# Second-layer w2 read in runs of 8 KB, its row pairs matched by a two-column turn of the gated products

## The chip, the cores and the metric

The kernel runs on one core of one Trainium2 chip. The metric is the device time of one execution in microseconds; the time before is the median of three runs, 2357.94 us (2357.77 to 2363.57). All arithmetic is in float32.

## The reference

Two layers of a diffusion backbone over 256 latent tokens and 256 context tokens of width 1024. Each layer has a token mixer (a gated linear attention and a neighbourhood attention, side by side) and then a mixture of experts, which is where the change lies. Cut to that part:

```python
for l in range(DEPTH):                       # DEPTH = 2
    ctx_out = l < DEPTH - 1
    ... mixer: x = x + mx[:, 2] * yx, the same for ctx in the first layer
    hx = rmsnorm(x, norm2_w[l]) * (1.0 + mx[:, 4]) + mx[:, 3]
    if ctx_out:                              # first layer: 512 tokens
        y = moe_ffn(concat(hx, hc), w_router, b_router, w1[l], w3[l], w2[l])
    else:                                    # second layer: 256 tokens
        y = moe_ffn(hx, w_router, b_router, w1[l], w3[l], w2[l])
    x = x + mx[:, 5] * y
return rmsnorm(x, final_norm_w)

def moe_ffn(h, ...):
    ... each token picks 2 of 16 experts; tokens are gathered by expert into padded blocks
    y = (silu(xb @ w1[e]) * (xb @ w3[e])) @ w2[e]      # w1, w3, w2: 1024 x 1024 each
    ... y weighted and added back to its tokens
```

## The kernel before

**Experts.** After the router, each of the 16 experts has one or more blocks of 32 tokens (BLK = 32). The number of blocks is known only on the chip: every engine reads it from a table (blocks) and loops over an expert's blocks. In the second layer there are 22 blocks, and all 16 experts have at least one. So all 192 MB of the layer's w1, w3 and w2 are read, whatever the tokens chose.

**Loading.** SyncE (SP) issues the weights. w1 and w3 of an expert come as four transfers of 2 MB (load_half), in which a partition reads 16 KB in one run. w2 is one transfer of 4 MB (load_expert, L435): partition p takes the rows k*128 + p for k = 0 to 7, so its runs are single rows of 1024 floats, 4 KB. There are two buffers for each of the three. In the loop at L495 to L507 SyncE waits until the gate_up of the last block of expert e is done (gu_ps) and then issues w1 and w3 of expert e + 2; then it waits until the down of that block is done (y_ps) and issues w2 of expert e + 2. After the last one it brings the aside-laid tokens back (L507).

**One block (expert_block).** TensorE (PE) works in four groups of 32 partitions at once: group q holds the 32 tokens for the columns 256q to 256q + 255 of the hidden layer. gate_up (L817) is done in two halves of 128 columns for each group, and each half gives gate and up side by side. ScalarE (ACT) takes the silu of the gate (L1111), VectorE (DVE) multiplies it with the up part into hblk (L1442). turn_hidden turns 128 x 128 of hblk (through turn, L516), and ScalarE copies the half out (L1115 for the first, L1119 for the second) to hbT. There the hidden feature k*128 + p stands in partition p, column group k; the first half gives all even k and the second all odd ones. down (L826) multiplies it with w2, over k = 0 to 7. The turn of the first half stands in the middle of the second gate_up. Down starts with k = 0, 2, 4, then come the second half's turn and that of the next block's tokens (turn_block), then k = 6, and k = 1, 3, 5, 7 after a wait for the second half's copy (hT_sb). ScalarE loads the next tokens (next_tokens, L1101) between the second silu and the second copy. VectorE copies the output out (L1447), and GpSimd (POOL) stores it and brings the tokens of later blocks (L1530, L1525).

**Matmul counts.** A float32 matmul shows as two MATMUL instructions in the trace, so the 12 matmuls of k = 0, 2, 4 are "x24", a whole down is x64 and a whole gate_up x128. A turn is one instruction.

After the last block the outputs are gathered, weighted and added (L1572, L1456 on), then come the final norm and the store. The first layer's expert stage has the same code and 39 blocks.

Of the kernel before, what the change touches and what calls it, by code (L numbers as in the profile page):

```python
# [19 lines left out]
P = 128  # L20
D = 1024
KT = D // P
# [14 lines left out]
BLK = 32  # L37
MAXB = TOK * 2 // BLK + NE
SLOTS = 4
XROWS = (MAXB + 2 * SLOTS) * BLK  # L40
YROWS = (MAXB + SLOTS) * BLK
RPAD = 128
# [3 lines left out]
ACT = mybir.ActivationFunctionType  # L46
# [78 lines left out]
def build(nc, x, c, ctx, c_ctx, w_ada, b_ada, norm1_w, norm2_w, w_in, w_gk_up, b_gk, gla_norm_w, rpb,  # L125
# [5 lines left out]
    with ExitStack() as cm:  # L131
# [48 lines left out]
        W2s = [[U[:, u:u + 2, :].rearrange("p a n -> p (a n)") for u in (2 - HOME[l], HOME[l])] for l in range(DEPTH)]  # L180
# [4 lines left out]
        hblk = E[:, 512:768]  # L185
        hbT = E[:, 768:1024].rearrange("p (c q s) -> p c q s", c=2, q=4)
        hbT_flat = E[:, 768:1024]
# [15 lines left out]
        ident = K[:, 0:128]  # L203
# [28 lines left out]
        ps = cm.enter_context(nc.psum_tensor("ps", [P, 8, 512], F32))  # L232
# [101 lines left out]
        def arrived(l, e, which, part=0):  # L334

            return w_in_sbuf[l][2 * (which + 3 * part) + e % 2], 16 * (e // 2 + 1)
# [66 lines left out]
        def _(sp):  # L403
# [18 lines left out]
            def load_half(l, e, which, part):  # L422

                cols = slice(part * KT // 2 * D, (part + 1) * KT // 2 * D)
                sp.dma_start(WG[e % 2][:, which, cols],  # L425
                             (w1, w3)[which][l, e].rearrange("(p k) n -> p (k n)", k=KT)[:, cols]).then_inc(arrived(l, e, which, part)[0], 16)

            def load_expert(l, e, which):

                src, half = (w1, w3, w2)[which][l, e], e % 2  # L430
                if which < 2:
                    for part in range(2):
                        load_half(l, e, which, part)
                else:
                    sp.dma_start(W2s[l][half].rearrange("p (k n) -> p k n", k=KT),  # L435
                                 src.rearrange("(k p) n -> p k n", p=P)).then_inc(arrived(l, e, which)[0], 16)
# [77 lines left out]
        def _(pe):  # L514
            def turn(dst, src, n=P):
                return nc.tensor.transpose(dst, src, ident[0:n, 0:n])  # L516
# [166 lines left out]
            for l in range(DEPTH):  # L683
# [146 lines left out]
                def turn_hidden(b, half):  # L830

                    pe.wait_ge(m["h_sb"], 2 * b + half + 1 + AHEAD["h_sb"])
                    turn(ps[:, (3, 6)[half], 0:P], hblk[:, half * P:half * P + P]).then_inc(m["hT_ps"], 1)

                def expert_block(b, e):

                    pe.wait_ge(m["xT_sb"], b + 1)
                    pe.wait_ge(*arrived(l, e, 0))
                    pe.wait_ge(*arrived(l, e, 1))
                    pe.wait_ge(m["h_sb"], 2 * b + 1)  # L840
                    for k in range(KT):
                        if k == KT // 2:
                            pe.wait_ge(*arrived(l, e, 0, 1))
                            pe.wait_ge(*arrived(l, e, 1, 1))
                        mm = gate_up(e, 0, k)
                    mm.then_inc(m["gu_ps"], 1)
                    pe.wait_ge(m["h_sb"], 2 * b + 2)
                    for k in range(KT):
                        if k == KT // 2:
                            turn_hidden(b, 0)  # L850
                        mm = gate_up(e, 1, k)
                    mm.then_inc(m["gu_ps"], 1)
                    pe.wait_ge(*arrived(l, e, 2))
                    pe.wait_ge(m["y_sb"], b + 1)
                    pe.wait_ge(m["hT_sb"], 2 * b + 1)
                    for k in (0, 2, 4):
                        down(e, k)
                    turn_hidden(b, 1)
                    turn_block(b + 1)
                    down(e, 6)  # L860
                    pe.wait_ge(m["hT_sb"], 2 * b + 2)
                    for k in (1, 3, 5, 7):
                        mm = down(e, k)
                    mm.then_inc(m["y_ps"], 1)
# [34 lines left out]
        def _(act):  # L899
# [99 lines left out]
            for l in range(DEPTH):  # L999
# [106 lines left out]
                with act.Fori(0, total) as b:  # L1106
                    load_table(7, ACT.Silu)
                    for half in range(2):
                        act.wait_ge(m["gu_ps"], 2 * b + (half + 1))
                        act.wait_ge(m["h_sb"], 2 * b + (half + 1))  # L1110
                        nc.scalar.activation(silu_g[:, half * P:half * P + P], ps[:, 1 + half, 0:P], ACT.Silu).then_inc(m["silu"], 1)  # L1111
                        if half == 0:
                            act.wait_ge(m["y_ps"], b + 1)
                            act.wait_ge(m["hT_ps"], 2 * b + 3)
                            nc.scalar.activation(hbT_flat[:, 0:P], ps[:, 3, 0:P], ACT.Copy).then_inc(m["hT_sb"], 1)  # L1115
                    act.wait_ge(m["xT_ps"], b + 1)
                    next_tokens(b + 1)
                    act.wait_ge(m["hT_ps"], 2 * b + 4)
                    nc.scalar.activation(hbT_flat[:, P:2 * P], ps[:, 6, 0:P], ACT.Copy).then_inc(m["hT_sb"], 1)  # L1119
                act.drain().then_inc(m["x_cur"], SLOTS)  # L1120
                meet(act, met_at(l, "experts"))
                for i in range(NQ):
# [506 lines left out]
```

## Time and profile before

| | |
|---|---|
| median of three runs | 2357.94 us |
| lowest, highest | 2357.77, 2363.57 us |
| the profiled execution's own time | 2356.35 us |
| its span (first to last instruction shown) | 2354.8 us |
| TensorE busy in the span | 1961.6 us (83%) |
| mean granted TensorE clock | 0.916 of full |
| read from memory, written | 558.88 MB, 36.85 MB |
| DMA queue of SyncE (q1) | 117492 packets, 501.72 MB, 54.8% of 16 engines' span |

The rows are read thus. Times of a row count in microseconds from the start of the span. An instruction group has its engine, line, operation, "output<-inputs", shapes and count. A time in square brackets is how long the engine stood idle ahead of the row, with what ended it. "SPq" rows are DMA issues by SyncE. The time of an issue is long when its queue is full. The tile ps is the accumulation memory, in_w the expert weights, expert_block holds hblk and hbT, token_block the tokens to be turned. The share of the DMA engines is the mean over 16 of them and can come out a little over 1.

### The profile page before, as it was taken

How to read it: one execution, taken by the hardware profiler on the slowest of the kernel's cores; microseconds unless marked ns; L12 is line 12 of the kernel's file. 1: busy time of each engine (PE TensorE's matmuls, PEld its weight loads, DVE VectorE, ACT ScalarE, POOL GpSimd, SP SyncE). 2: the span in 40 equal slices, each digit the busy share in tenths (PEclk: the TensorE clock that was granted, in tenths of full speed). 3: DMA queues.
4: the chain of work that ended last, by engine and by line, in shares of the span. 5: the costliest groups of instructions: out<-in, count | busy, mean ns of one | idle time of the engine just before them, and what ended most of it. 6: DMA issues, size and time to landing. Idle time of an engine off the chain costs nothing.

```text
span 2354.8 us, 42332 instructions
## 1 busy us (share of the span) xinstructions
PE 1961.6 (83%) x17514; PEld 1071.8 (46%) x17514; DVE 461.8 (20%) x1186; ACT 524.4 (22%) x1066; POOL 312.1 (13%) x607
## 2 busy tenths in 40 slices
PE   5999999999996899997787399999997757845662
PEld 3444455544444455554443244455786324422331
DVE  3113333310023011110000511334213000000002
ACT  3043333300003222221111205334202111101111
POOL 0110000000001333332222200000000312211112
PEclk9999999999996999999999599999998879977776
DMA  9975211132346499899997755121575999999981
GB/s 324 350 276 196 82 64 36 36 125 72 125 178 247 179 404 403 340 405 409 410 411 294 219 186 200 51 72 36 197 303 197 385 413 408 410 413 417 416 330 67
DMA packets 163817, 593.82 MB, mean 252 GB/s; under 512 B 33628, under 2 KB 36116, under 8 KB 147060
## 3 DMA queue, kind: packets, MB, share of 16 engines
q1 hardware_dynamic: 117492, 501.72, 54.8%
q0 software_dynamic: 25408, 48.43, 5.9%
q10 hardware_dynamic: 20800, 41.94, 5.0%
q8 instruction: 95, 1.56, 0.3%
q14 instruction: 22, 0.18, 0.0%
HBM read 558.88 MB, written 36.85 MB: 253 GB/s over the span
## 4 chain that ended last, share of the span: by engine, by line
PE 60%; DMA 26%; SPq 6%; DVE 3%; issue 2%; ACT 2%; POOL 1%; DVEq 0%; POOLq 0%; ACTq 0%
DMA units<-in_w 21%; PE ps L534 19%; PE ps L537 14%; PE ps L817 9%; SPq L425 5%; PE ps L826 5%; PE ps L516 3%; DMA units<-in_w_ada 2%; PE ps L546 2%; PE ps L640 2%; PE ps L657 1%; PE ps L590 1%; PE ps L581 1%; PE ps L611 1%; ACT units L989 1%
## 5 line engine op out<-in xcount | busy, mean ns | idle before, releaser
L817 PE MATMUL ps<-units,expert_block 128*32 128x256 f32 x7808 | 485.5, 402 | 129.7 <-DMA units<-in_w 116.7
L534 PE MATMUL ps<-units 128*128 128x512 f32 (+1 forms) x1408 | 475.1, 499 | 14.8 <-ACT units L989 8.2
L817 PEld LDWEIGHTS ps<-units,expert_block 128*32 128x32 f32 x7808 | 260.0, 115 | 327.0 <-issue 188.1
L537 PE MATMUL ps<-units 128*128 128x512 f32 x800 | 368.9, 600 | 0.0
L534 PEld LDWEIGHTS ps<-units 128*128 128x128 f32 x1408 | 268.0, 191 | 219.7 <-issue 194.3
L826 PE MATMUL ps<-units,expert_block 128*32 128x256 f32 x3904 | 264.4, 416 | 88.7 <-DMA units<-in_w 88.7
L1530 POOL DMA_DIRECT2D expert_out<-output_blocks x256 | 126.9, 496 | 711.3 <-DVE output_blocks L1447 672.3
L537 PEld LDWEIGHTS ps<-units 128*128 128x128 f32 x800 | 143.4, 190 | 159.9 <-issue 157.6
L826 PEld LDWEIGHTS ps<-units,expert_block 128*32 128x32 f32 x3904 | 125.5, 118 | 197.0 <-DMA units<-in_w 99.7
L1518 POOL DMA_INDIRECT dispatched<-units,choice_slots x12 | 11.6, 963 | 1082.3 <-DVE choice_slots L1424 1079.2
L1442 DVE TENSOR_TENSOR expert_block<-expert_block,ps 128x128 f32<-128x128 f32 x122 | 35.1, 287 | 590.2 <-ACT expert_block L1111 590.2
L1525 POOL DMA_DIRECT2D token_blocks<-dispatched x288 | 142.8, 499 | 60.7 <-issue 32.5
L1111 ACT ACTIVATE expert_block<-ps 128x128 f32<-128x128 f32 x122 | 33.7, 277 | 519.6 <-PE ps L817 519.6
L516 PE MATMUL ps<-constants,units 128*128 128x128 f32 x498 | 80.3, 303 | 76.7 <-DVE units L1457 55.5
L516 PEld LDWEIGHTS ps<-constants,units 128*128 128x128 f32 x498 | 64.6, 156 | 120.7 <-issue 93.7
L971 ACT ACT_TABLE_LOAD x68 | 87.2, 1283 | 61.6 <-POOLq L1537 58.2
L927 ACT ACTIVATE units<-ps 128x512 f32<-128x512 f32 (+1 forms) x32 | 15.7, 490 | 246.9 <-PE ps L534 246.9
L1444 DVE COPY expert_block<-ps 128x256 f32<-128x256 f32 x61 | 25.9, 424 | 192.5 <-PE ps L516 192.5
L546 PE MATMUL ps<-units,silu_c 128*32 128x128 f32 x1536 | 49.9, 286 | 14.3 <-DMA units<-in_w_ada 12.6
L546 PEld LDWEIGHTS ps<-units,silu_c 128*32 128x32 f32 x1536 | 43.8, 115 | 30.9 <-issue 26.9
L1119 ACT ACTIVATE expert_block<-ps 128x128 f32<-128x128 f32 x61 | 16.9, 277 | 173.5 <-PE ps L516 173.5
L1447 DVE COPY output_blocks<-ps 128x256 f32 x61 | 25.9, 424 | 137.7 <-PE ps L826 137.7
(173 smaller groups left out, 1294.7 us busy)
## 6 DMA issues: line engine op xcount, KB each, us to landing
units<-in_w SPq DMA_DIRECT2D x128, 2048.0 KB, 25.7
units<-in_w SPq DMA_DIRECT2D x32, 4096.0 KB, 41.3
units<-in_w_in SPq DMA_DIRECT2D x26, 2048.0 KB, 9.1
units<-in_w_ada ACTq DMA_DIRECT2D x20, 2048.0 KB, 11.3
token_blocks<-dispatched POOLq DMA_DIRECT2D x288, 32.0 KB, 6.2
units<-in_w_ada SPq DMA_DIRECT2D x4, 2048.0 KB, 18.2
units<-in_w_bo_gla SPq DMA_DIRECT2D x4, 2048.0 KB, 8.5
units<-in_w_out SPq DMA_DIRECT2D x4, 2048.0 KB, 7.9
```

Source lines behind the costliest of these rows:

```text
L425: sp.dma_start(WG[e % 2][:, which, cols], (w1, w3)[which][l, e].rearrange("(p k) n -> p (k n)", k=KT)[:, cols]).then_inc(arrived(l, e, whi ...
L516: return nc.tensor.transpose(dst, src, ident[0:n, 0:n])
L534: mm = nc.tensor.matmul(ps[:, i, 0:N], w[:, k, i * P:(i + 1) * P], src[:, k, 0:N], start=(k == 0), stop=(k == kk - 1), skip_group_check=True)
L537: mm = nc.tensor.matmul(ps[:, BANK[cix, i], :], hTs[l][:, k, i * P:(i + 1) * P], w[:, k, :], start=(k == 0), stop=(k == kk - 1), skip_grou ...
L546: mm = nc.tensor.matmul(dst[32 * j:32 * j + 32, :], csil[:, k, :], w[:, k, j * P:(j + 1) * P], start=(k == 0), stop=(k == KT - 1), skip_gr ...
L640: nc.tensor.matmul(b, gt[t0:t0 + CH, d, 3, (cc // 2) * P:(cc // 2 + 1) * P], V[t0:t0 + CH, cc // 2, h * DV:(h + 1) * DV], start=True, stop ...
L817: mm = nc.tensor.matmul(ps[32 * q:32 * q + 32, 1 + half, 0:2 * P].rearrange("s (w n) -> s w n", w=2), xbT[:, k % 2, k // 2, :], WG[e % 2][ ...
L826: mm = nc.tensor.matmul(ps[32 * q:32 * q + 32, 4, 0:256], hbT[:, k % 2, k // 2, :], W2s[l][e % 2][:, c0:c0 + 256], start=(k == 0), stop=(k ...
L971: nc.scalar.activation(warm[:, j:j + 1], epst[0:1, :], function)
L1442: nc.vector.tensor_tensor(hblk[:, cols], silu_g[:, cols], ps[:, 1 + half, P:2 * P], ALU.mult).then_inc(m["h_sb"], 1)
L1525: pool.dma_start(xblk[32 * q:32 * q + 32, 256 * s:256 * s + 256], xbuf[bass.ds(b * BLK, BLK), 256 * q:256 * q + 256]).then_inc(x_landed[l] ...
L1530: pool.dma_start(ybuf[bass.ds(b * BLK, BLK), 256 * q:256 * q + 256], yblk[32 * q:32 * q + 32, 256 * s:256 * s + 256]).then_inc(y_stored[l] ...
```

## The change

In the second layer alone (PAIRED = (1,)), w2 is read so that partition p takes, for q = 0 to 3, the two neighbouring rows 256q + 2p and 256q + 2p + 1, one run of 8 KB each. So the hidden features 256q + 2p + a must stand in partition p. The turn of the hidden products changes to fit: from each half of hblk the even and then the odd columns (64 columns at a step of two) are taken as the stationary operand of an ordinary matmul with the identity, which gives 64 partitions x 128 columns for each. The first half fills partitions 0 to 63 and the second 64 to 127, so there are four such pieces in a block. ScalarE's copies become 64 x 256. Every k of down now needs both halves, so in this layer the turn of the next tokens and that of the second half, and the wait for its copy, stand ahead of all 32 matmuls of down.

```diff
--- before.py
+++ after.py
@@ -37,6 +37,7 @@
 BLK = 32
 MAXB = TOK * 2 // BLK + NE
 SLOTS = 4
+PAIRED = (1,)
 XROWS = (MAXB + 2 * SLOTS) * BLK
 YROWS = (MAXB + SLOTS) * BLK
 RPAD = 128
@@ -431,6 +432,9 @@
                 if which < 2:
                     for part in range(2):
                         load_half(l, e, which, part)
+                elif l in PAIRED:
+                    sp.dma_start(W2s[l][half].rearrange("p (q n) -> p q n", q=4),
+                                 src.rearrange("(q p a) n -> p q (a n)", q=4, a=2)).then_inc(arrived(l, e, which)[0], 16)
                 else:
                     sp.dma_start(W2s[l][half].rearrange("p (k n) -> p k n", k=KT),
                                  src.rearrange("(k p) n -> p k n", p=P)).then_inc(arrived(l, e, which)[0], 16)
@@ -830,6 +834,13 @@
                 def turn_hidden(b, half):
 
                     pe.wait_ge(m["h_sb"], 2 * b + half + 1 + AHEAD["h_sb"])
+                    if l in PAIRED:
+                        for a in range(2):
+                            odd = hblk[:, half * P + a:half * P + P:2]
+                            dst = ps[64 * half:64 * half + 64, (3, 6)[half], a * P:a * P + P]
+                            mm = nc.tensor.matmul(dst, odd, ident, start=True, stop=True, skip_group_check=True)
+                        mm.then_inc(m["hT_ps"], 1)
+                        return
                     turn(ps[:, (3, 6)[half], 0:P], hblk[:, half * P:half * P + P]).then_inc(m["hT_ps"], 1)
 
                 def expert_block(b, e):
@@ -852,6 +863,14 @@
                     mm.then_inc(m["gu_ps"], 1)
                     pe.wait_ge(*arrived(l, e, 2))
                     pe.wait_ge(m["y_sb"], b + 1)
+                    if l in PAIRED:
+                        turn_block(b + 1)
+                        turn_hidden(b, 1)
+                        pe.wait_ge(m["hT_sb"], 2 * b + 2)
+                        for k in range(KT):
+                            mm = down(e, k)
+                        mm.then_inc(m["y_ps"], 1)
+                        return
                     pe.wait_ge(m["hT_sb"], 2 * b + 1)
                     for k in (0, 2, 4):
                         down(e, k)
@@ -1112,11 +1131,17 @@
                         if half == 0:
                             act.wait_ge(m["y_ps"], b + 1)
                             act.wait_ge(m["hT_ps"], 2 * b + 3)
-                            nc.scalar.activation(hbT_flat[:, 0:P], ps[:, 3, 0:P], ACT.Copy).then_inc(m["hT_sb"], 1)
+                            if l in PAIRED:
+                                nc.scalar.activation(hbT_flat[0:64, :], ps[0:64, 3, 0:2 * P], ACT.Copy).then_inc(m["hT_sb"], 1)
+                            else:
+                                nc.scalar.activation(hbT_flat[:, 0:P], ps[:, 3, 0:P], ACT.Copy).then_inc(m["hT_sb"], 1)
                     act.wait_ge(m["xT_ps"], b + 1)
                     next_tokens(b + 1)
                     act.wait_ge(m["hT_ps"], 2 * b + 4)
-                    nc.scalar.activation(hbT_flat[:, P:2 * P], ps[:, 6, 0:P], ACT.Copy).then_inc(m["hT_sb"], 1)
+                    if l in PAIRED:
+                        nc.scalar.activation(hbT_flat[64:P, :], ps[64:P, 6, 0:2 * P], ACT.Copy).then_inc(m["hT_sb"], 1)
+                    else:
+                        nc.scalar.activation(hbT_flat[:, P:2 * P], ps[:, 6, 0:P], ACT.Copy).then_inc(m["hT_sb"], 1)
                 act.drain().then_inc(m["x_cur"], SLOTS)
                 meet(act, met_at(l, "experts"))
                 for i in range(NQ):
```

The order of TensorE's instructions in one block of the second layer, from the second half of gate_up to the end of down. Before (L516 with expert_block is turn_hidden, with token_block turn_block):

```order
L817 MATMUL ps<-units,expert_block 32x256 [waits h_sb_1]
L817 MATMUL ps<-units,expert_block 32x256 x15
L516 MATMUL ps<-constants,expert_block 128x128 [waits h_sb_1]
L817 MATMUL ps<-units,expert_block 32x256 x16
L826 MATMUL ps<-units,expert_block 32x256 [waits hT_sb_1,y_sb_1,w2_in_1_0]
L826 MATMUL ps<-units,expert_block 32x256 x11
L516 MATMUL ps<-constants,expert_block 128x128 [waits h_sb_1]
L516 MATMUL ps<-constants,token_block 128x128 [waits x_cur_1]
L516 MATMUL ps<-constants,token_block 128x128
L826 MATMUL ps<-units,expert_block 32x256 x4
L826 MATMUL ps<-units,expert_block 32x256 [waits hT_sb_1]
L826 MATMUL ps<-units,expert_block 32x256 x15
```

The same place after (L821 is gate_up, L841 the new turn_hidden, L520 with token_block turn_block, L830 down):

```order
L821 MATMUL ps<-units,expert_block 32x256 [waits h_sb_1]
L821 MATMUL ps<-units,expert_block 32x256 x15
L841 MATMUL ps<-constants,expert_block 64x128 [waits h_sb_1]
L841 MATMUL ps<-constants,expert_block 64x128
L821 MATMUL ps<-units,expert_block 32x256 x16
L812 REGISTER_ALU [waits y_sb_1,w2_in_1_0]
L520 MATMUL ps<-constants,token_block 128x128 [waits x_cur_1]
L520 MATMUL ps<-constants,token_block 128x128
L841 MATMUL ps<-constants,expert_block 64x128 [waits h_sb_1]
L841 MATMUL ps<-constants,expert_block 64x128
L830 MATMUL ps<-units,expert_block 32x256 [waits hT_sb_1]
L830 MATMUL ps<-units,expert_block 32x256 x31
```

The 12 matmuls that stood ahead of the second turn now stand behind it, and the wait for w2 moves ahead of both turns. Of SyncE's queue, one expert of the loop, before:

```order
L499 REGISTER_ALU
L425 DMA units<-in_w 128x4096 [waits gu_ps_1]
L425 DMA units<-in_w 128x4096 x3
L503 REGISTER_ALU
L435 DMA units<-in_w 128x8x1024 [waits y_ps_1]
```

And after, at the same place:

```order
L503 REGISTER_ALU
L426 DMA units<-in_w 128x4096 [waits gu_ps_1]
L426 DMA units<-in_w 128x4096 x3
L507 REGISTER_ALU
L436 DMA units<-in_w 128x4x2048 [waits y_ps_1]
```

Nothing moves there; the transfer of w2 has four runs of 2048 floats for each partition in place of eight of 1024.

## Rows read from the trace of the kernel before

**Rows 1.** Chain of waits, shares of the span by line (page, part 4)
```profile
DMA units<-in_w 21%; PE ps L534 19%; PE ps L537 14%; PE ps L817 9%; SPq L425 5%; PE ps L826 5%; PE ps L516 3%; DMA units<-in_w_ada 2%; PE ps L546 2%; PE ps L640 2%; PE ps L657 1%; PE ps L590 1%; PE ps L581 1%; PE ps L611 1%; ACT units L989 1%
```

**Rows 2.** Windows: length, busy us (count) of PE, PEld, DVE, ACT, POOL; clock, DMA share, GB/s
```profile
1838.90:2285.40 446.50, 283.75 (x3920) 143.93 (x3912) 28.77 (x81) 59.56 (x142) 79.28 (x161) 0.81 1.01 410
2285.40:2303.40 18.00, 17.23 (x263) 8.99 (x263) 2.27 (x6) 3.22 (x8) 3.97 (x8) 0.91 0.10 32
```

**Rows 3.** Waits of TensorE and SyncE, 1838 to 2290: us in total, times, longest
```profile
PE ps L817 <- DMA units<-in_w: 109.6, 22, 8.3
PE ps L826 <- DMA units<-in_w: 49.7, 14, 6.0
...
SPq L425 <- PE ps L817: 164.4, 14, 24.2
```

**Rows 4.** DMA queues, 1930 to 1934, then 1937 to 1943: packets, MB, share
```profile
q1 hardware_dynamic: 400, 1.64, 102.5%
...
q1 hardware_dynamic: 173, 2.57, 100.7%
```

**Rows 5.** Line L435 (w2), 1840 to 2290: issues, and time from issue to landing
```profile
L435 SPq DMA_DIRECT2D units<-in_w x14: 379/1164/3097, 1843.0 to 2244.0; - x14
...
DMA to landing us min/median/max: 31.9/41.7/43.6
```

**Rows 6.** Timeline of the last block: start, us, engine, line, operation
```profile
2296.63 1.93 PE L817 MATMUL ps<-units,expert_block 128*32 128x256 f32 x32
...
2298.38 1.48 PE L826 MATMUL ps<-units,expert_block 128*32 128x256 f32 x24
2298.63 0.28 ACT L1111 ACTIVATE expert_block<-ps 128x128 f32<-128x128 f32 x1 [1.62 <-PE ps L817]
2298.85 0.42 ACT L1101 ACTIVATE token_block<-token_blocks 128x256 f32 x1
2298.94 0.29 DVE L1442 TENSOR_TENSOR expert_block<-expert_block,ps 128x128 f32<-128x128 f32 x1 [3.56 <-ACT expert_block L1111]
...
2299.79 0.33 PE L516 MATMUL ps<-constants,expert_block 128*128 128x128 f32 x1
...
2299.96 0.38 PE L516 MATMUL ps<-constants,token_block 128*128 128x128 f32 x2
2300.16 0.28 ACT L1119 ACTIVATE expert_block<-ps 128x128 f32<-128x128 f32 x1 [0.90 <-PE ps L516]
...
2300.27 2.37 PE L826 MATMUL ps<-units,expert_block 128*32 128x256 f32 x40
...
2302.95 0.42 DVE L1447 COPY output_blocks<-ps 128x256 f32 x1 [2.15 <-PE ps L826]
```

**Rows 7.** Timeline of down in the block before it, from the landing of w2
```profile
2285.41 2.73 PE L826 MATMUL ps<-units,expert_block 128*32 128x256 f32 x24 [2.67 <-DMA units<-in_w]
...
2288.33 0.64 PE L516 MATMUL ps<-constants,token_block 128*128 128x128 f32 x2
...
2288.90 2.37 PE L826 MATMUL ps<-units,expert_block 128*32 128x256 f32 x40
```

**Rows 8.** Timeline: an activation of 128x256 out of ps
```profile
2339.90 0.47 ACT L981 ACTIVATE output_blocks<-ps,constants 128x256 f32<-128x256 f32 x1 [1.09 <-PE ps L666]
```

**Rows 9.** Timeline: the first issue of the loop of weights
```profile
1838.89 2.55 SPq L425 DMA_DIRECT2D units<-in_w  x4
```

**Rows 10.** Timeline of TensorE from one landing of w2 to the next, two blocks
```profile
2001.82 2.79 PE L826 MATMUL ps<-units,expert_block 128*32 128x256 f32 x24 [5.53 <-DMA units<-in_w]
...
2022.60 3.66 PE L817 MATMUL ps<-units,expert_block 128*32 128x256 f32 x64 [1.01 <-DMA units<-in_w]
...
2034.40 2.79 PE L826 MATMUL ps<-units,expert_block 128*32 128x256 f32 x24 [6.01 <-DMA units<-in_w]
```

**Rows 11.** Timeline of SyncE: an issue of w2, and the next of w1 and w3
```profile
2023.93 1.58 SPq L435 DMA_DIRECT2D units<-in_w  x1
2048.55 6.72 SPq L425 DMA_DIRECT2D units<-in_w  x4
```

## The prediction

> **What bounds the kernel now.** I read the chain of waits first. Transfers of the expert weights (units<-in_w) end 21% of the span, more than any other entry [rows 1]. The change is in the second layer alone, so next come the windows over its expert stage. From 1838.9 to 2285.4 us the DMA engines are busy 1.01 of the time while TensorE is busy 283.75 of 446.5 us; in the 18 us after that the DMA share is 0.10 and TensorE is busy 17.23 of 18 [rows 2]. So there are two regimes, a long one set by bytes and a short tail set by TensorE. The waits say the same: TensorE waits 109.6 us for w1 and w3 and 49.7 us for w2, all 14 times for w2; SyncE waits for TensorE 14 times before it issues w1 and w3 [rows 3], and whether that wait starves the DMA engines is asked below. The last w2 lands at 2285.41, and from there work on TensorE runs to the last output block, which VectorE copies at 2302.95 [rows 6, 7].
>
> **Part 1: w2 in runs of 8 KB.** A w2 is 4 MB: 1024 packets of 4 KB before, 512 of 8 KB after. What a packet costs is in two windows of pure traffic. In 4 us, 400 packets carry 1.64 MB (4 KB each) at a share of 102.5%: 4 x 16 x 1.025 / 400 = 0.164 us. In 6 us the runs of w1 and w3 carry 2.57 MB, which is 157 packets of 16 KB (the other 16 of the 173 are completion writes) at 100.7%: 6 x 16 x 1.007 / 157 = 0.616 us [rows 4]. No row has an 8 KB packet. A straight line through the two sizes gives 37.7 ns for each KB and 13.3 ns for each packet, so 8 KB take 315 ns. Bounds: two packets of 4 KB, 328 ns, if the packet overhead does not go; half a 16 KB packet, 308 ns, if 8 KB already have the byte rate of 16 KB. I take 315, since the overhead is the one thing that differs between the two rows. A w2 then takes 512 x 315 / 16 = 10.08 us in place of 1024 x 164 / 16 = 10.50, a saving of 0.42 us (ends 0 and 0.64).
>
> Only those w2 count that are issued inside the stretch where the engines are never idle: 14 [rows 5]. The first two of the layer are issued before it, and the stretch begins when SyncE gets TensorE's word at 1838.89 [rows 9], which their landing does not set. Saving 14 x 0.42 = 5.8 us (ends 0 and 9.0).
>
> The Trainium skill (DMA: Bandwidth & Descriptors, Why small descriptors are slow) gives the overhead of a packet as about 3 cycles beside one per 32 bytes. By it 4 KB cost 131 cycles and 8 KB 259, an estimate of 1.1% less for the same bytes, 0.12 us for a w2 and 1.7 us in all; my sum below would turn from -2.3 to +1.8. The rows show 13.3 ns and not 3 cycles, so I go by them.
>
> **Part 2: down waits for both halves.** Before, down starts with k = 0, 2, 4, which need only the half turned earlier; under these 12 matmuls run the silu, the product and the turn of the second half. After, every k needs partitions of both halves, so all 32 matmuls stand behind the second turn and its copy. Take G, the end of the second gate_up: 2296.63 + 1.93 = 2298.56 [rows 6]. Before, down ends at 2300.27 + 2.37 = 2302.64, G + 4.1. After, at the full clock:
> ScalarE's silu and then the copy of the next tokens end at 2298.85 + 0.42 = 2299.27, G + 0.7; VectorE's product is done at 2299.23, so it isn't late. TensorE turns the next block, 0.38 us plus about 0.1 for the load ahead of it, and streams on to the hidden half: until G + 1.1. The hidden half is now two real f32 matmuls with 128 moving columns. 32 instructions of 256 columns, four side by side, take 1.93 us, of which 0.2 is the pipe: 0.214 us for 256 columns, 0.107 for 128. Two instructions for each f32 matmul, so four: 0.43 us, plus 0.2 for the pipe, G + 1.7. ScalarE's copy grows from 128 to 256 elements: 0.28 us [rows 6] to 0.47, the row of a 128x256 activation out of ps [rows 8]. Down starts at G + 2.2. Its 64 instructions need 16 x 0.214 + 0.2 = 3.6 us, end G + 5.8. That is 1.7 us later. The turn of the first half, inside gate_up, takes 0.43 us of streaming where one turn took 0.107: 0.3 us more. So a block costs TensorE 2.0 us more (ends 1.8 and 2.5, by how exactly the two small matmuls overlap their weight loads).
>
> 22 blocks pay this. Where is it hidden? In the stretch bound by bytes, under TensorE's waits for DMA. The tightest place is an expert of two blocks. After w2 lands at 2001.82, TensorE waits 1.01 us at 2022.60 and 6.01 us at 2034.40 [rows 10]. The first block there costs about 1.2 us (below), the second 2.0, the next gate_up 0.3: 3.5 of 7.0 us of waiting, so TensorE still waits for w2 and no lag is carried on. Behind TensorE stands SyncE's queue of weights: w1 and w3 of the expert after next leave at 2048.55, when the w2 issued at 2023.93 has, with the median 41.7 us to its landing, until 2065.6 to go [rows 5, 11]. That is 17 us of work still queued, and the word comes at most 3.5 us later. The DMA engines don't starve. The cover fails only at the two ends:
>
> - Start: the first block's turn of a half delays SyncE's first issue at 1838.89 by 0.3 us.
> - Tail, first block: before, down runs from 2285.41 (T) to 2288.90 + 2.37 = T + 5.9, its first 24 instructions in 2.73 us, twice the 1.48 of the other block: the granted clock is at half there, the 1.2 GHz level, and TensorE had waited for the DMA just ahead [rows 6, 7]. After, w2's arrival is waited for ahead of the turns: 0.64 us for the tokens, 4 x 0.214 + 0.3 = 1.15 for the half, 0.45 for the copy: down starts at T + 2.2. If the clock rises as long after T as before (3.5 us), 12 instructions run at half rate and 52 at full: end T + 6.5, 0.6 us later. If the rise counts from down's start, 32 run at half rate: T + 7.6, 1.7 us later. I take the middle, 1.2.
> - Tail, second block: all exposed, 2.0 us. The copy at 2302.95 and all behind it (stores, gather, final norm) move with it.
>
> Costs 0.3 + 1.2 + 2.0 = 3.5 us (ends 2.6 and 4.6).
>
> **Sum.** -5.8 + 3.5 = -2.3 us. The profiled execution took 2356.35 us (span 2354.8) and would take 2354.0; it stands 1.6 us below the median of 2357.94, which goes to 2355.6. Ends: -9.0 + 2.6 = -6.4 and 0 + 4.6 = +4.6. Nothing under 0.3% (7.1 us) can be told from no change here. The case is decided by the duration of one 8 KB packet: with costs of 3.5 us there is no change at 320 ns, 0.3% faster needs 304 ns or less, and 0.3% slower comes at 336.
>
> **Rivals.**
> 1. More is saved than the packets' overhead. In the whole stretch the engines also carry tokens and outputs beside w2, and fewer, longer packets may wait less for each other. For: the share is 1.01, so every gain in bytes is a gain in time. Against: it needs 304 ns, under the bound that the 16 KB runs show. Half as much again beyond the better bound, 0.8 us for each w2: -11.2 + 3.5, about -8 us, 2350.
> 2. The edit brings no rate, with runs cut at 4 KB or overhead that goes by bytes. For: no row shows 8 KB. Against: 16 KB runs are seen uncut. Then 0 + 3.5: 2361.4.
> 3. TensorE becomes the bound in the two-block experts. Past the 3.5 us that are left of its waits, each further us of lag costs one us in each of the 5 such experts in the stretch. For: they stand nearly side by side. Against: it needs a block that is twice as dear as worked out. One us over, and 2 us more in the tail: 5 + 2 - 2.3 = +5, 2363.
> 4. Slower. A partition reads w2 in four runs that lie 1 MB apart, where now there are eight runs 512 KB apart, and neighbouring partitions start 8 KB apart instead of 4. If that makes the reads collide in memory, the place is each of 14 w2 and the price is 0.032 us for each ns of a packet; from 336 ns it decides. At 5% under today's byte rate (345 ns): 14 x (11.04 - 10.50) + 3.5 = +11 us, 2369. Against: runs with a step of 512 KB go at 164 ns, on the line, and w1 and w3, whose partitions read 32 KB apart, show nothing either. The Trainium skill (DMA: Bandwidth & Descriptors, Latency and other measured facts) reports copies slowing from 207 to 164 GB/s as the pitch between partitions goes from 512 KiB to 2 MiB. An estimate halfway is 11% off the rate, some +20 us. The trace of before doesn't show such a loss at its own step of 512 KB.
>
> **Chances.** The forecast 0.62, its own range 2351.5 to 2362.5; rival 1 0.14; rival 2 0.08; rival 3 0.04; rival 4 0.12. Rivals 2 and 3 and the forecast are within 0.3%, but for small shares of either side: faster 0.15, same 0.71, slower 0.14. The range for 8 in 10 is 2349.5 to 2363.5.
>
> **What would show it.** Packets: in a window of pure w2 traffic the queue should show 8 KB packets at 315 ns, and the time between two landings of w2 in one-block experts should fall by 0.4 us. The last w2 should land 5 to 6 us earlier. TensorE's block: down should start 2.2 us after the second gate_up ends and the hidden half should be four instructions. The stretch from the last w2's landing to the last output copy should be 3.2 us longer than 17.5. The prediction is wrong if the DMA share in the stretch falls under 1 (starved), if the packets are over 328 ns or under 308, or if the bubble lets the clock drop in the last block.

## The result and the profile after

| | before | after |
|---|---|---|
| median | 2358.66 us (20 runs, 2354.13 to 2363.57) | 2363.28 us (20 runs, 2358.43 to 2371.05) |
| the profiled execution's own time, span | 2356.35, 2354.8 us | 2362.49, 2360.9 us |
| packets of SyncE's queue (q1) | 117492 | 109300 |

The ratio after to before is 1.0021, 95% interval 1.0013 to 1.0030: 0.2% slower, some 3 to 7 us. The forecast was 2.3 us faster. The time is inside the stated range, but on the other side of before.

The profiles divide into five stretches. Bounds are the store of the tokens aside, SyncE's first issue of the loop of weights, the landing of the last w2 (TensorE's first wait for it that ends), VectorE's last output copy, and the end. To judge scatter, both kernels were profiled a second time (e5, e11 below); the differences are of the means of two.

| us | before | before, second profile | after | after, second profile | difference |
|---|---|---|---|---|---|
| up to the store aside | 1798.3 | 1797.9 | 1799.6 | 1802.2 | +2.8 |
| start, to the first issue | 40.6 | 43.2 | 44.0 | 43.9 | +2.0 |
| stretch, to the last landing | 446.5 | 446.8 | 443.7 | 444.9 | -2.4 |
| tail, to the last output copy | 17.5 | 17.6 | 21.8 | 20.7 | +3.7 |
| rest | 51.9 | 52.0 | 51.8 | 51.9 | 0 |

Of the first row more below. The windows over the expert stage of after answer to [rows 2] (columns as there: length, busy time of PE, PEld, DVE, ACT and POOL with counts, clock, DMA share, GB/s):

```profile
1840.00:1845.00 5.00, 4.23 (x38) 1.94 (x38) 0.53 (x2) 1.02 (x3) 1.96 (x4) 0.68 0.41 107
1843.60:2287.30 443.70, 291.80 (x4040) 156.09 (x4040) 28.82 (x81) 63.57 (x142) 79.28 (x160) 0.85 1.00 412
2287.30:2306.40 19.10, 17.40 (x232) 9.25 (x236) 1.85 (x5) 3.52 (x8) 3.97 (x8) 0.83 0.08 22
```

The engines are as full as before in the stretch and move a little more in a second (412 GB/s for 410). They are not full just ahead of it: 0.41 in the five microseconds from 1840, where SyncE issues only at 1843.59 (from 1841.0 to 1843.5 the share is 0.21). Before, the share was 1.04 in the four microseconds ahead of the first issue, so there the engines never ran dry. A window with the packets of w2 alone, 1931 to 1935 us (packets, MB, share of 16 engines), is the row that [rows 4] lacked:

```profile
q1 hardware_dynamic: 207, 1.70, 101.7%
```

8 KB for each packet, with a mean duration of 4 x 16 x 1.017 / 207 = 0.314 us; 315 ns were forecast. TensorE's last block in the timeline (start, us, engine, line, operation), which answers to [rows 6]:

```profile
2300.95 1.93 PE L821 MATMUL ps<-units,expert_block 128*32 128x256 f32 x32
...
2303.64 0.44 PE L520 MATMUL ps<-constants,token_block 128*128 128x128 f32 x2 [0.75 <-ACT token_block L1120]
...
2304.00 0.66 PE L841 MATMUL ps<-constants,expert_block 128*64 128x128 f32 x4
...
2304.70 0.38 ACT L1142 ACTIVATE expert_block<-ps 64x256 f32<-64x256 f32 x1 [1.11 <-PE ps L841]
2305.13 3.66 PE L830 MATMUL ps<-units,expert_block 128*32 128x256 f32 x64 [0.47 <-ACT expert_block L1142]
...
2309.11 0.42 DVE L1472 COPY output_blocks<-ps 128x256 f32 x1 [4.57 <-PE ps L830]
```

The second gate_up ends at 2302.88 and down starts at 2305.13, G + 2.25 (G + 2.2 was forecast). The first block of the tail, from the landing of the last w2, which answers to [rows 7]:

```profile
2287.32 0.68 PE L520 MATMUL ps<-constants,token_block 128*128 128x128 f32 x2 [2.99 <-DMA units<-in_w]
...
2287.93 1.12 PE L841 MATMUL ps<-constants,expert_block 128*64 128x128 f32 x4
...
2289.51 5.75 PE L830 MATMUL ps<-units,expert_block 128*32 128x256 f32 x64 [0.47 <-ACT expert_block L1142]
```

Down ends 7.9 us after the landing, where it ended 5.9 after it before: its 64 instructions take 5.75 us and not 3.66. The granted clock is 0.50 from 2287.0 to 2293.5, 6.5 us, where before it was 0.50 for some 3.5 us from the landing. The same place in the second profile of after (e11):

```profile
2290.93 0.43 PE L520 MATMUL ps<-constants,token_block 128*128 128x128 f32 x2 [2.01 <-DMA units<-in_w]
2291.29 0.66 PE L841 MATMUL ps<-constants,expert_block 128*64 128x128 f32 x4
2292.41 5.35 PE L830 MATMUL ps<-units,expert_block 128*32 128x256 f32 x64 [0.47 <-ACT expert_block L1142]
```

Here the turns still run at the full clock, the drop to 0.50 comes some 1.7 us after the landing, and down ends 6.8 us after it.

### The profile page after: what moved, and what is told of

The parts are those of the page before. It is cut to its first block, busy times and chain, and to the rows that moved or that the text cites. A ratio compares the mean times of both kernels' runs of the same rounds, so it can differ in the third digit from the quotient of the medians.

```text
span 2360.9 us, 42596 instructions
## 1 busy us (share of the span) xinstructions
PE 1972.5 (84%) x17646; PEld 1087.4 (46%) x17646; DVE 462.6 (20%) x1186; ACT 528.8 (22%) x1066; POOL 312.0 (13%) x607
## 3 DMA queue, kind: packets, MB, share of 16 engines
q1 hardware_dynamic: 109300, 501.72, 54.4%
## 4 chain that ended last, share of the span: by engine, by line
PE 61%; DMA 27%; DVE 3%; SPq 3%; issue 2%; ACT 2%; POOL 1%; another core or an unknown queue 0%; DVEq 0%; POOLq 0%; ACTq 0%
DMA units<-in_w 22%; PE ps L538 19%; PE ps L541 14%; PE ps L821 9%; PE ps L830 6%; PE ps L520 3%; SPq L426 3%; DMA units<-in_w_ada 2%; PE ps L550 2%; PE ps L644 2%; PE ps L661 1%; PE ps L594 1%; PE ps L585 1%; PE ps L615 1%; ACT units L1008 1%
## 5 line engine op out<-in xcount | busy, mean ns | idle before, releaser
L821 PE MATMUL ps<-units,expert_block 128*32 128x256 f32 x7808 | 472.3, 394 | 116.2 <-DMA units<-in_w 103.5
L821 PEld LDWEIGHTS ps<-units,expert_block 128*32 128x32 f32 x7808 | 256.0, 113 | 305.3 <-issue 164.4
L830 PE MATMUL ps<-units,expert_block 128*32 128x256 f32 x3904 | 264.5, 422 | 49.4 <-DMA units<-in_w 39.1
L830 PEld LDWEIGHTS ps<-units,expert_block 128*32 128x32 f32 x3904 | 129.7, 121 | 160.5 <-DMA units<-in_w 43.5
L1130 ACT ACTIVATE expert_block<-ps 128x128 f32<-128x128 f32 x122 | 33.8, 277 | 542.2 <-PE ps L821 542.2
L520 PE MATMUL ps<-constants,units 128*128 128x128 f32 x498 | 81.2, 306 | 76.1 <-DVE units L1482 55.0
L520 PEld LDWEIGHTS ps<-constants,units 128*128 128x128 f32 x498 | 65.6, 157 | 120.2 <-issue 94.0
L946 ACT ACTIVATE units<-ps 128x512 f32<-128x512 f32 (+1 forms) x32 | 15.7, 490 | 247.0 <-PE ps L538 247.0
L520 PE MATMUL ps<-constants,token_block 128*128 128x128 f32 x122 | 27.3, 309 | 44.0 <-DMA units<-in_w 38.0
```

Of the source, the lines that this page charges most:

```text
L821: mm = nc.tensor.matmul(ps[32 * q:32 * q + 32, 1 + half, 0:2 * P].rearrange("s (w n) -> s w n", w=2), xbT[:, k % 2, k // 2, :], WG[e % 2][ ...
L830: mm = nc.tensor.matmul(ps[32 * q:32 * q + 32, 4, 0:256], hbT[:, k % 2, k // 2, :], W2s[l][e % 2][:, c0:c0 + 256], start=(k == 0), stop=(k ...
```

## The experiments

**Theory A**: the long runs do save in the stretch, and the new order of turns and down costs more than that at both ends. **Theory B**: the long runs bring next to nothing or do the harm themselves. The first four runs take the change apart. Their runs of before have the median 2358.66 us (35 runs).

### e1: the transfer alone

```diff
+                elif l in PAIRED:
+                    sp.dma_start(W2s[l][half].rearrange("p (q n) -> p q n", q=4),
+                                 src.rearrange("(q p a) n -> p q (a n)", q=4, a=2)).then_inc(arrived(l, e, which)[0], 16)
```

> Only the transfer of w2 in the second layer is changed to runs of 8 KB; the order of TensorE's work and the turns are those of before, so the hidden products meet the wrong rows of w2 (the work is the same in amount). Theory A (the runs of 8 KB do save, the new order of turns and down costs it back at both ends of the second expert stage): faster than before by 3 to 6 us; from SyncE's first issue of the loop to the last landing of w2 3 to 6 us less than 446.5 us, and 17.5 us from there to the last output copy as before. Theory B (the runs of 8 KB bring nothing or little, and the loss is in them): within 1 us of before or slower.

2357.04 us, ratio 0.9994 (0.9982 to 1.0006): not told apart from before. Stretch 443.5 us, so 3.2 us less than the mean of 446.7 of the two profiles of before, and tail 17.5: inside A. The time is not: 1.6 us less by the medians, where A had 3 to 6. The start takes 43.4 us, though nothing in it was touched but the packets of w2.

### e2: the turns and the order alone

```diff
-                elif l in PAIRED:
-                    sp.dma_start(W2s[l][half].rearrange("p (q n) -> p q n", q=4),
-                                 src.rearrange("(q p a) n -> p q (a n)", q=4, a=2)).then_inc(arrived(l, e, which)[0], 16)
```

(against the changed kernel)

> Only the turns and the order of TensorE's work are changed; w2 is read in runs of 4 KB as before, so the hidden products meet the wrong rows (the work is the same in amount). Theory A: slower than before by 7 to 10 us: 4.2 us in the tail from the last landing of w2 to the last output copy, 2 to 4 us at the start, where the first issue of the loop waits for the first block's gate_up, and the stretch between them as long as before (446.5 us). Theory B: slower by about 4 us, the tail alone, and the late start in the profile of the changed kernel is scatter.

2363.29 us, ratio 1.0018 (1.0008 to 1.0029): 4.6 us slower by the medians, below A's 7 to 10 and near B's figure of 4. Stretch 447.5, tail 20.3 (+2.8), start 43.2. With e1 beside it, the loss is in the turns and the order and not in the transfer. The start is as long as in the second profile of before (e5, 43.2 us), so it is no clear part of this run's loss.

### e3: the wait for w2 behind the turns

```diff
-                    pe.wait_ge(*arrived(l, e, 2))
-                    pe.wait_ge(m["y_sb"], b + 1)
                     if l in PAIRED:
                         turn_block(b + 1)
                         turn_hidden(b, 1)
+                    pe.wait_ge(*arrived(l, e, 2))
+                    pe.wait_ge(m["y_sb"], b + 1)
+                    if l in PAIRED:
                         pe.wait_ge(m["hT_sb"], 2 * b + 2)
```

> The changed kernel with TensorE's waits for w2 and for the output bank moved behind the turns of the next tokens and of the second half, just ahead of down. Theory A: 2 us faster than the changed kernel (so about 3 us slower than before), since the first block of the last expert has its turns and its copy done while w2 is on its way, and down starts within 0.5 us of the landing; the first tail block then ends about 5.9 us after the landing in place of 7.9. The second block's 2.2 us and the late start stay. Rival: no change within 1 us, if the clock is what delays that block and not the order.

2359.82 us, ratio 1.0008 (0.9999 to 1.0018): 3.5 us under the changed kernel by the medians (2 were expected), 1.2 over before (about 3 were expected). The first block of the tail in its timeline:

```profile
2288.38 0.44 PE L520 MATMUL ps<-constants,token_block 128*128 128x128 f32 x2 [0.75 <-ACT token_block L1121]
2288.75 0.66 PE L841 MATMUL ps<-constants,expert_block 128*64 128x128 f32 x4
2289.96 3.66 PE L830 MATMUL ps<-units,expert_block 128*32 128x256 f32 x64 [0.56 <-ACT expert_block L1143]
```

Now the turns wait for ScalarE's tokens and not for w2, and down waits for the copy. TensorE doesn't stand for a DMA here, the granted clock is 1.00 from 2284.5 to the end of this down, and down takes 3.66 us. TensorE's rows don't show the landing, but SyncE's do: the last w2 is issued at 2243.43 and lands 46.3 us later, at 2289.7. Down starts 0.2 us behind it, when the copy is done too (2289.44 + 0.38), and ends 3.9 us behind it in place of 7.9. From this landing to the last output copy (2307.55) it is 17.8 us, almost the 17.5 of before.

### e4: the pairing made in gate_up

The columns of w1 and w3 can be taken in any order. With the even ones in the first half and the odd in the second, half a of group q holds the features 256q + 2p + a after an ordinary turn, and nothing downstream changes.

```diff
+ROWS = (1, 2)
...
+                elif ROWS[l] > 1:
+                    R = ROWS[l]
+                    sp.dma_start(W2s[l][half].rearrange("p (q n) -> p q n", q=KT // R),
+                                 src.rearrange("(q p a) n -> p q (a n)", q=KT // R, a=R)).then_inc(arrived(l, e, which)[0], 16)
...
-                        c0 = k * D + 256 * q + P * half
+                        R, kk = ROWS[l], 2 * q + half
+                        c0 = k * D + kk // R * (R * P) + kk % R
...
-                                              xbT[:, k % 2, k // 2, :], WG[e % 2][:, :, c0:c0 + P],
+                                              xbT[:, k % 2, k // 2, :], WG[e % 2][:, :, c0:c0 + R * (P - 1) + 1:R],
```

> w2 in the second layer in runs of 8 KB, but the pairing is made in gate_up: the columns of w1 and w3 are taken at a step of two, the first half of a group the even and the second the odd ones, so that the turns, the copies and the order of down stay those of before. Theory A: the full saving without the cost, 3 to 6 us faster than before (2353 to 2355), gate_up instructions as long as before (about 0.379 us each). Rival: TensorE reads its moving operand more slowly at a step of 8 bytes; then gate_up takes longer, at double the time 3.7 us more for each half, all of it exposed in the tail (some 7 us) and the time is slower than before.

2357.27 us, ratio 0.9995 (0.9984 to 1.0007): not told apart from before, where 3 to 6 us were expected. Stretch 443.5, tail 16.3, so the cost of the tail is gone (the first tail block runs at the upper clock in this profile: 1.50 us for its first 24 instructions where before had 2.73). Reading at a step of two costs little: 32 instructions in 2.02 us for 1.93. Still only 1.4 us are gained by the medians, about as in e1, where the stretch alone is 3.2 shorter.

### e5, e6: what makes the start late with long packets

The first silu of the stage waits for the first block of tokens, which GpSimd brings while the w2 of expert 1 is on its way. **Theory A'**: each 2 KB packet of tokens waits in its engine for a packet of w2, so the length of those sets when the tokens arrive. e5 is the kernel before, unchanged. e6 changes one w2:

```diff
+                elif (l, e) == (1, 1):
+                    sp.dma_start(W2s[l][half].rearrange("p (q n) -> p q n", q=4),
+                                 src.rearrange("(q p a) n -> p q (a n)", q=4, a=2)).then_inc(arrived(l, e, which)[0], 16)
```

> The kernel before, unchanged, for a second profile. Theory C (the clock at the start was a matter of luck in the first profile): from the store of the tokens aside to SyncE's first issue of the loop 40.6 to 43 us, from GpSimd's first token transfer to ScalarE's first table load 9.2 us as in the first profile, stretch 446.5 to 447.5 us. Theory D: 40.6 us again, so the 43.2 to 44.0 of the other profiles are all due to edits.

> The kernel before with one w2 alone, that of expert 1 of the second layer, read in runs of 8 KB (this expert's hidden products meet the wrong rows; the work is the same in amount). It is on its way while GpSimd brings the first tokens. Theory A' (a 2 KB packet of tokens waits in each engine behind one packet of w2, so longer ones make the tokens late): from GpSimd's first token transfer to ScalarE's first table load 10.3 us in place of 9.2, and the stretch as long as before, 446.5 to 447.5. Rival (the late tokens in the four profiles with 8 KB came from elsewhere): 9.2 us.

e5 took 2359.13 us in its one run, e6 2360.41. GpSimd's first token transfers and the table load of ScalarE that follows their arrival, in e5:

```profile
1825.54 7.95 POOL L1525 DMA_DIRECT2D token_blocks<-dispatched  x16 [3.75 <-DMA dispatched<-units,choice_slots]
1825.93 7.68 PE L817 MATMUL ps<-units,expert_block 128*32 128x256 f32 x96 [0.67 <-DVE expert_block L1435]
1835.16 1.28 ACT L971 ACT_TABLE_LOAD   x1 [24.97 <-POOLq L1537]
1837.45 3.59 PE L817 MATMUL ps<-units,expert_block 128*32 128x256 f32 x32
```

and in e6:

```profile
1828.48 7.93 POOL L1529 DMA_DIRECT2D token_blocks<-dispatched  x16 [4.00 <-DMA dispatched<-units,choice_slots]
1828.60 6.99 PE L821 MATMUL ps<-units,expert_block 128*32 128x256 f32 x96 [0.67 <-DVE expert_block L1439]
1838.74 1.28 ACT L975 ACT_TABLE_LOAD   x1 [25.94 <-POOLq L1541]
```

9.6 us and 10.3 us. e6 is at A''s figure. With 4 KB packets the interval is 9.2 (before), 9.6 (e5) and 9.3 us (e2), with 8 KB 10.3 (e6), 10.4 (after), 10.4 (e1), 10.7 (e3), 10.3 (e4) and 10.8 (e11). Theory C holds too: in e5 the second gate_up of the first block takes 3.59 us at a granted clock of 0.50, where the first profile of before had it in 1.93 at 1.00. So 1.7 us of the difference between the starts of 40.6 and 43.2 us are the clock. The full clock is the rarer case: e1 to e6 and both profiles of after all have this gate_up at the lower level (3.27 to 3.64 us). Ahead of the turn in front of it TensorE had stood 2.73 us in the first profile of before, 3.59 in e5, and 4.1 to 5.4 in the others. Whether a longer wait for the tokens also brings the lower clock is not shown: e5 and e2 have it without long packets.

### e7, e8: still longer runs

ROWS = (1, 4) and ROWS = (1, 8) in e4: runs of 16 and 32 KB, columns of gate_up at a step of 16 and 32 bytes.

> Runs of 16 KB for w2 in the second layer: four neighbouring rows for a partition, and the columns of gate_up at a step of four, all else as before. If a packet has a fixed cost of 9 ns, as the rate (not the mean duration) of the windows with 4 KB and 16 KB gives: the stretch falls to 440.5 to 441 us, 6 less than with 4 KB. If the tokens wait behind w2's packets in proportion: from the first token transfer to the first table load about 12.5 us in place of 9.2. Net about 2 to 3 us faster than before. Rival: the step of 16 bytes slows gate_up, seen in the length of its instructions (0.379 us).

> The same with runs of 32 KB, one for each partition, and columns at a step of eight. By the fixed cost of a packet the stretch falls to 439.5 us (7.3 less than with 4 KB). By the waiting of tokens the start takes up to 7 us more if a 32 KB run is one packet: then no gain, 2356 to 2360. If it is cut into 16 KB packets, as the run of the one above.

2377.05 us, ratio 1.0076 (1.0058 to 1.0093), and 2383.93 us, 1.0104 (1.0088 to 1.0121); before in the same rounds 2359.91. Both expectations of the time missed, for the rival's reason. A gate_up in the last block of e7:

```profile
2303.13 11.13 PE L823 MATMUL ps<-units,expert_block 128*32 128x256 f32 x96
2314.19 0.33 PE L521 MATMUL ps<-constants,expert_block 128*128 128x128 f32 x1
2314.45 3.81 PE L823 MATMUL ps<-units,expert_block 128*32 128x256 f32 x32
```

and in e8:

```profile
2307.15 11.25 PE L823 MATMUL ps<-units,expert_block 128*32 128x256 f32 x96
```

32 instructions take 3.81 us, twice the 1.93 of columns side by side. So TensorE is the bound where experts have two blocks (busy 29.5 of 30 us from 1960 to 1990 us in both) and in the tail, and these kernels can't show what the packets save in time. Rival 3's mechanism, which the change does not reach, is seen at work here. The waiting of the tokens they do show. In e7 and in e8:

```profile
1823.81 7.95 POOL L1531 DMA_DIRECT2D token_blocks<-dispatched  x16 [3.75 <-DMA dispatched<-units,choice_slots]
...
1836.09 1.28 ACT L977 ACT_TABLE_LOAD   x1 [27.62 <-POOLq L1543]
```

```profile
1823.85 7.93 POOL L1531 DMA_DIRECT2D token_blocks<-dispatched  x16 [4.00 <-DMA dispatched<-units,choice_slots]
...
1839.51 1.28 ACT L977 ACT_TABLE_LOAD   x1 [31.16 <-POOLq L1543]
```

12.3 us with packets of 16 KB (12.5 expected) and 15.7 with 32 KB. The same first tokens, in 2 KB packets, beside another queue's packets of 4, 8, 16, 32 KB: 9.4, 10.5, 12.3, 15.7 us. The tokens do get later with the length of w2's packets, by 0.2 to 0.3 us for each KB. That each of their packets waits for one of w2, as A' has it, is an explanation that fits; no run counts them.

### e9, e10: the wait for the first tokens out

The first silu does not need those tokens: block 0 gets its own by a matmul. The wait stands for a slot's reuse, and GpSimd itself waits for the same landing.

```diff
-                act.wait_ge(m["x_here"], 1)
                 act.sem_inc(m["x_cur"], 1)
```

e9 is e4 with this, e10 the kernel before with this, both in both layers.

> Columns by two (runs of 8 KB, turns and order of before), and ScalarE's wait for the first token block ahead of its loop over blocks taken out in both layers; GpSimd itself waits for that block before it goes on, and ScalarE still waits for every block that it copies. Theory A' (tokens that queue behind w2's packets hold the first silu, this idles TensorE, and with it the loop's first transfers): from the store of the tokens aside to SyncE's first issue 37 to 40 us in place of 43.3, the stretch 443.5 us or, where the engines are still busy with the w2 before it, up to 2 more; 4 to 6 us faster than before, 2353 to 2355. Rival: the first block waits for something else and the time stays at 2357.

> The kernel before with that wait alone taken out. Theory A': 1 to 3 us faster than before, and 3 to 4 us slower than the one above, which is what 14 transfers of w2 by 8 KB are worth. If the saving of the long runs were eaten at the start alone, the two would differ by more than the 1.4 us that stood between columns by two and before; if the runs of 8 KB bring nothing, they are equal.

e9 2350.00 us, ratio 0.9964 (0.9950 to 0.9979): 7.9 us faster than before (2357.94 in these rounds), where 4 to 6 were expected. e10 2352.51 us, ratio 0.9978 (0.9965 to 0.9991): 5.4 faster, where 1 to 3 were expected; part of it comes ahead of the second layer's experts, as the wait is out in the first layer too (the store aside of the second layer is at 1793.7 us, 4 us earlier than in either profile of before). The first block and SyncE's first issue in e9:

```profile
1823.23 7.96 PE L823 MATMUL ps<-units,expert_block 128*32 128x256 f32 x96 [0.67 <-DVE expert_block L1440]
1829.42 0.28 ACT L1116 ACTIVATE expert_block<-ps 128x128 f32<-128x128 f32 x1 [12.45 <-PE ps L823]
...
1831.38 2.02 PE L823 MATMUL ps<-units,expert_block 128*32 128x256 f32 x32
...
1833.46 1.92 SPq L426 DMA_DIRECT2D units<-in_w  x4
```

The silu starts while TensorE is still in the gate_up, so TensorE doesn't stand ahead of the second gate_up, which goes at the upper clock, and the first issue comes 38.2 us after the store aside instead of 43.3 in e4. But only 1.8 of these 5.1 us are left at the last landing: the stretch takes 446.8 us in e9 and 443.5 in e4, as the engines are still busy with the w2 issued earlier when the first issue comes (share 0.99 from 1831.4 to 1833.4, against 0.25 in the two microseconds ahead of e4's issue). In e10 the stretch grows to 450.0 us in the same way. The store aside itself comes at 1795.2 us in e9, 2.1 earlier than in e4. The two kernels e9 and e10 differ by 2.5 us, e4 and before by 1.4; 3 to 4 were expected. The intervals are too wide to separate these. e9 has the lowest median of all, 2350.00 us, and e10 beats both kernels of the case as well.

### e11, e12

e11 is the changed kernel again. e12 is e9 with ROWS = (2, 2).

> The changed kernel, unchanged, for a second profile. Stretch 443.5 to 444, tail 19.7 to 21.8 us (the spread from where the granted clock rises in the first tail block), start 43.5 to 44.

> Columns by two in both layers, and the wait for the first token block out. The first layer has 39 blocks and its expert stage is bound by bytes only in part: 1 to 2 us less than the kernel with the second layer alone if the 9 ns of a packet count there, 2352 to 2354. Rival: nothing more, where TensorE sets that stage.

e11: 2365.07 us in one run; tail 20.7 and start 43.9 as expected, the stretch 444.9 where 443.5 to 444 were expected. e12: 2352.43 us, ratio 0.9979 (0.9966 to 0.9992): faster than before and as expected in time, but not 1 to 2 us faster than e9. In the first layer the long runs bring nothing that can be told.

## Why the prediction was wrong

It forecast -2.3 us from a saving of 5.8 and costs of 3.5; the medians moved by +4.6 (interval +3 to +7). By its steps:

- **What bounds the kernel**: right. DMA bytes in the stretch, TensorE in the tail; no transfer starved in the stretch (share 1.00), and TensorE still waited for all 14 of w2, 38.0 us in all in place of 49.7 [rows 3]. Rival 3 is out.
- **The duration of an 8 KB packet**: 315 ns forecast, 314 measured. Rivals 1, 2 and 4 fall with that: rival 1 needed 304 ns, the runs of rival 2 aren't cut, and of rival 4's 345 ns at a step of 1 MB nothing is seen.
- **What a w2 saves, the first step that failed**: 0.42 us forecast, 5.8 in all; the stretch gives 2.4 to 3.2. The sum multiplied mean durations, but [rows 4] show shares of 102.5% for 4 KB and 100.7% for 16 KB: the durations add up to more than the time, so an engine's packets overlap, the short ones more. What counts is packets by time. The one window of 8 KB above gives 4 x 16 / 207 = 0.309 us, but four microseconds are short for this. Over eight windows of 4 KB packets alone (before and e5, 46 us, 4599 packets) it is 160.0 ns, and over thirteen of 8 KB packets alone (after, e1 and e4, 76 us, 3897 packets) 312.0 ns. So a w2 goes from 10.24 to 9.98 us, 0.26 less, 3.6 us for 14. The share was in the row that I took the duration from. From the first landing of a w2 in the stretch to the last, 13 of them, it takes 410.6 and 411.2 us in the profiles of before, 408.1 and 409.2 in those of after, 407.8 in e1 and 408.2 in e4: 0.2 us for each. The remaining difference to 0.26 is not explained.
- **The start, the second step that failed**: 0.3 us forecast for the turn inside gate_up. Two things were left out. At the lower clock the turn holds gate_up up for 1.05 us (after, 1838.98 to 1840.03) where the single turn took 0.4 at the same clock (e1, 1838.14 to 1838.55), so 0.65 more. And w2's first packets share the engines with the first tokens, so longer ones bring those 1.1 us later (the means of the 4 KB and the 8 KB kernels above; 0.7 from e5 to e6). The start took 44.0 and 43.9 us, against 40.6 and 43.2; the 40.6 has the full clock in it. The prediction had treated the w2 transfers that are issued ahead of the loop as free of any effect.
- **The second block of the tail**: 2.0 us forecast. The time from the start of its gate_up to the output copy grew from 11.9 to 14.0, 2.2 us. Right.
- **The first block of the tail**: 1.2 us (0.6 to 1.7) forecast; 2.1 and 1.0 in the two profiles of after. That the clock decides here was right, but neither of the two ways that the prediction allowed for is what came: the lower clock lasted 6.5 us from the landing in one profile, and began only 1.7 us after it in the other. It scatters more than the range allowed, and the middle was a guess. e3 shows what the place is worth: without standing for w2 ahead of the turns down takes 3.66 us and ends 4.0 us sooner after the landing, and the kernel is 3.5 us faster by the medians. It takes away the wait and the turns behind it together and doesn't tell them apart.

With the measured terms the sum is -2.4 + 2.0 + 3.7 = +3.3 us, inside the interval of the result. The sign of the forecast failed by the saving, 3.4 us too large, and by the costs, 5.7 us where 3.5 were forecast. The other 1.3 us are not explained. The part ahead of the store aside, in which the change does nothing, took 1799.6 to 1802.2 us in the four profiles that have the new turns (after, e2, e3, e11) and 1796.2 to 1801.4 in the seven others that keep the wait. That may be scatter or an effect of the program's layout; no experiment told these apart, and it stays open. So is, within the interval, how much of the 4.6 us it holds.

## What to carry to other kernels

Take the worth of a longer descriptor from packets by time, in several windows that hold nothing else, not from the mean duration of a packet. Then look for small transfers of another queue that share the engines with it, as these get later with its length. An issue that comes earlier is worth only as much as the engines would have stood idle: 1.8 of 5.1 us in e9. If two rows must be paired for a longer run, make the pairing in the operand that is free to permute (here the columns of the matmul before), so that no step of the chain has to wait for both halves. And when a stage is bound by bytes, its start and its tail are still bound by the chain of one block: anything added to the block is paid there in full.

## What the runs showed of the hardware

- Packets of 4 KB and 8 KB take an engine 160.0 and 312.0 ns by count, though their mean durations are 164 and 314 ns: 8 ns are saved for each pair that becomes one.
- A transfer of 2 KB packets on one queue is slowed by the packet length of another: 9.4, 10.5, 12.3 and 15.7 us for the same first tokens beside packets of 4, 8, 16 and 32 KB.
- A run of 32 KB goes as one packet: e8's window from 1934.5 to 1939 us shows 56 packets with 1.84 MB.
- TensorE reads float32 columns at a step of two almost as fast as side by side (32 instructions in 2.02 us for 1.93), at a step of four or eight half as fast (3.81 and 3.87, e7 and e8), all at a granted clock of 1.00.
- The granted clock of one block at either end, half or full, is worth 1 to 2 us. TensorE had stood 2.99 us for a DMA ahead of the block whose down took 5.75 us (after), and not for a DMA ahead of the one of 3.66 us (e3). The wait alone doesn't decide it: in e4 a wait of 1.75 us was followed by the upper clock, and in e11 one of 2.01 us by 1.7 us at the upper and then 3.4 us at the lower.
